# Where the state tails are turned inside a chunk of matmuls, and two neighbours of theirs, in a hybrid decoder trunk on eight cores

## The chip, the cores and the metric

One Trainium2 chip, eight cores, all running the same program on their own share of the tokens; no core talks to another. Each core has TensorE (PE, with PEld for its weight loads), VectorE (DVE), ScalarE (ACT), GpSimd (POOL) and the sync engine (SP). The metric is the device time of the slowest core in microseconds (us).

## The reference

Two layers. Each one normalises x, projects it once to 4352 columns, gives these to three mixers, concatenates, projects back and adds; then a gated FFN with a convolution of width 3 follows. Cut to what the change touches:

```
proj = rmsnorm(x) @ w_in                        # 2048 -> 4352
# A: pooling: trailing mean over 2/4/8/16 rows minus the row, then a 128x128 map per group, times scale
y_pool  = (pooled - u_pool) @ pool_w * pool_scale
# B: short gated convolution (width 3)
y_sconv = gate_b * conv3(gate_c * h_b)
# C: Conformer: GLU, depthwise convolution (width 31), channel RMSNorm, silu
v       = glu_a * sigmoid(glu_g)
y_cconv = silu(rmsnorm(conv31(v) + b))
x = x + concat(y_pool, y_sconv, y_cconv) @ w_out
x = x + (silu(up_c[:, :5632]) * up_c[:, 5632:]) @ w_down
```

Every mixer also returns the last rows of its input (15, 2, 30 and 2 rows for prompts, the same for samples): these are the new states, called tails below.

## The kernel before

Each core holds 1056 prompt columns and 128 sample columns (T = 1184) with channels on the partitions. All work is cut into **chunks** (`chunk`, line 385): one 128-column slice of a weight matrix, fetched by POOL's DMA queue into a ring of five slots, times the whole activation. A chunk of a projection has 16 steps (k = 0 to 15), each of three matmuls (512, 512 and 160 columns, line 397), so 48 matmuls that accumulate into one of two PSUM tensors, pA or pB, in turn. While one is being filled, VectorE or ScalarE empties the other.

Every engine runs its own list of instructions in the order in which the Python code issues them, and waits on semaphores where a dependency asks for it. So the order is written by hand, with two lists:

- `midq`: work put in the middle of the next chunk. Each entry names a step; after that step's three matmuls, its function issues matmuls into the other PSUM tensor. The width-31 convolution (`cconv_pe`, line 685: 96 matmuls on 32-row blocks, then a ScalarE copy with bias, line 431), the pooling product (`pool_mm`, line 830: three matmuls, then a scaled ScalarE copy, line 433) and the sums for norms (line 473) go this way.
- `deferred`: work put at the end of the next chunk. `store_tail` (line 524) puts a tail there: TensorE transposes the tail into one half of pC (line 528), ScalarE copies it to a small buffer and starts its DMA to the output (line 533).

Directly behind some chunks `load_state_T` (line 509) turns the old state of the mixer: one to four transposes into a half of pC (line 514), then a ScalarE copy. Tails and states take the two halves of pC in turn. Two tails and then a state therefore means that the state takes the half of the first tail.

The mixers of a layer come in this order. Six pairs of a **gate chunk** G0 to G5 and a **value chunk** A0 to A5 (Conformer). Then six triples **C, H, B** of the short convolution (gate c, h, gate b), with a pooling chunk **P** ahead of each of the triples 2 to 5: P3, then C2 H2 B2, P2, C3 H3 B3, and so on. After A, H and P chunks two tails are deferred; G, C and P chunks are followed by a state turn. In ten places of a layer (after G1 to G5, C0 and C2 to C5) tails and a state turn meet.

VectorE, in the Conformer part, multiplies the gate chunk by the norm factor, waits for ScalarE's sigmoid, multiplies again, does nine small multiply-adds for the sample columns of the convolution before, multiplies the value chunk (three instructions, the last of 30 columns: they make v and the sources of the tails), in layer 0 builds a taps matrix, and then does 22 more small operations. In the short-convolution part `cc_norm_out` (line 750) normalises the convolution's result in VectorE and issues a silu on ScalarE.

Of the kernel before, what the change touches and what calls it, by code (L numbers as in the profile page):

```python
# [212 lines left out]
def build_program():  # L213
# [79 lines left out]
    E = [Buf(k * EW, EW) for k in range(3)]  # L293
# [25 lines left out]
    def slot(m):  # L319
        return mixR[:, m * T:(m + 1) * T]  # L320
# [4 lines left out]
    def ccf(i):  # L325
        return mixF[:, i * T:(i + 1) * T]
# [9 lines left out]
    def ccres(i):  # L336
        return [("m", 2 * i), ("m", 2 * i + 1)]
# [9 lines left out]
    midq = []  # L347
# [29 lines left out]
    deferred = []  # L377
# [7 lines left out]
    def chunk(src_ap, nk, order, rhs_fn, rhs_res):  # L385

        base, wres = wload(src_ap, nk)
        psn = next_ps()
        ps = PS[psn]
        other = "pB" if psn == "pA" else "pA"  # L390
        mids = midq[:]
        midq.clear()
        pend = deferred[:]
        deferred.clear()
        for j, k in enumerate(order):
            for (c0, n) in BLKS:
                S.op("pe", lambda e, j=j, k=k, c0=c0, n=n: e.matmul(  # L397
                    ps[:, c0:c0 + n], lhsT=wr[:, base + k, :], rhs=rhs_fn(k)[:, c0:c0 + n],
                    start=(j == 0), stop=(j == nk - 1)),
                    reads=wres + rhs_res(k), writes=[psn])  # L400
            for step, fn in mids:
                if j == step:
                    fn(other)
        for f in pend:
            f()
        return psn

    def proj(wd, l, col0):
# [241 lines left out]
    for l in range(DEPTH):  # L650
# [28 lines left out]
        def cconv_pe(psn, i, l=l):  # L679
            ps = PS[psn]  # L680
            wt = slot(2 * i)[:, 0:1024].rearrange("p (a b) -> p a b", b=32)
            for (c0, n) in ((0, 512), (512, 512), (1024, NP - 1024)):
                for q in range(8):
                    for j in range(4):
                        S.op("pe", lambda e, c0=c0, n=n, q=q, j=j: e.matmul(  # L685
                            ps[32 * j:32 * j + 32, c0:c0 + n], lhsT=wt[:, 8 * j + q, :],
                            rhs=XS[j][:, 4 * q + c0:4 * q + c0 + n], start=(q == 0), stop=(q == 7)),
                            reads=slres(2 * i) + slres(12 + j), writes=[psn])
            act(ccf(i)[:, 0:NP], ps[:, 0:NP], AF.Identity, [psn, "vecs"], ccres(i), bias=V(("cb", l), i))
# [21 lines left out]
        for i in range(6):  # L711
            Eb = E[i % 2]
            Ebf = Eb.ap.bitcast(BF16)
            sg = tb[0]
            if i == 0:
                mid_stats()
            elif i > 1:
                midq.append((8, lambda psn, i=i: cconv_pe(psn, i - 2)))
            psn = proj(w_in_d, l, o4 + D_CC + i * 128)
            ps = PS[psn]  # L720
            if i > 1:
                cconv_spread(i - 1, E[(i - 1) % 2])
            pc, cres = load_state_T()
            act(Eb.ap[:, VS:VS + 480], pc, AF.Copy, cres, Eb.part(VS, VS + 608))
            if i == 0 and l > 0:
                act(sg.ap, ps[:, 0:T], AF.Copy, [psn], sg.res)
                dve_tt(sg.ap, sg.ap, R0[:], ALU.mult, sg.res + ["R0"], sg.res)
            else:
                mul_r(sg.ap, ps[:, 0:T], 0, T, psn, sg.res)
            act(sg.ap, sg.ap, AF.Sigmoid, sg.res, sg.res)  # L730
            dve_tt(sg.ap, sg.ap, R0[:], ALU.mult, sg.res + ["R0"], sg.res)
            if i > 0:
                cconv_sample(i - 1, E[(i - 1) % 2], 22, 31)
            if i > 1:
                cconv_sq(i - 2)
            psn = proj(w_in_d, l, o4 + i * 128)
            ps = PS[psn]
            vres = Eb.part(0, VT_P)
            dve_tt(Ebf[:, 30:30 + NP], ps[:, 0:NP], sg.ap[:, 0:NP], ALU.mult, [psn] + sg.res, vres)
            dve_tt(Eb.ap[:, VS + 480:VS + 608], ps[:, NP:T], sg.ap[:, NP:T], ALU.mult, [psn] + sg.res, Eb.part(VS, VS + 608))  # L740
            dve_tt(Eb.ap[:, VT_P:VT_P + 30], ps[:, NP - 30:NP], sg.ap[:, NP - 30:NP], ALU.mult, [psn] + sg.res, Eb.part(VT_P, VT_P + 30))
            if i == 0:
                cconv_spread(0, Eb)
            if l == 0:
                taps_matrix(i)
            store_tail(Eb.ap[:, VT_P:VT_P + 30], 30, Eb.part(VT_P, VT_P + 30), o_cconv_p[l, :, i * 128:(i + 1) * 128])
            store_tail(Eb.ap[:, VS + 480:VS + 608], 128, Eb.part(VS, VS + 608), o_cconv_s[l, 22 * 16:30 * 16, i * 128:(i + 1) * 128])
            cconv_sample(i, Eb, 0, 22)

        def cc_norm_out(i, l=l):  # L750
            yt = E[2]
            dve_stt(yt.ap[:, 0:T], ccf(i), V(("cg", l), i), tb[1].ap, ccres(i) + [("ccs", i)] + tb[1].res + ["vecs"], yt.res,
                    op1=ALU.mult)
            act(slot(2 * i), yt.ap[:, 0:T], AF.Silu, yt.res, ccres(i))


# [37 lines left out]
        def pool_group(g, l=l):  # L794
            kwin = (2, 4, 8, 16)[g]
            E0, E1, E2 = PE_
            psn = proj(w_in_d, l, g * 128)
            zero(E0.ap[:, 0:P_OFF], E0.res)
            ps = PS[psn]
            pc, cres = load_state_T()  # L800
            act(E0.ap[:, PS_OFF:PS_OFF + 240], pc, AF.Copy, cres, E0.res)
            mul_r(E0.ap[:, P_OFF:P_OFF + NP], ps[:, 0:NP], 0, NP, psn, E0.res)
            mul_r(E0.ap[:, PS_OFF + 240:PS_OFF + 368], ps[:, NP:T], NP, T, psn, E0.res)
            store_tail(E0.ap[:, P_OFF + NP - 15:P_OFF + NP], 15, E0.res, o_pool_p[l, :, g * 128:(g + 1) * 128])
            store_tail(E0.ap[:, PS_OFF + 240:PS_OFF + 368], 128, E0.res, o_pool_s[l, 7 * 16:15 * 16, g * 128:(g + 1) * 128])
            cur = E0
            others = [E1, E2]
            sh = 1
            step = 0
            while sh < kwin:  # L810
                nxt = others[step % 2]
                dve_tt(nxt.ap[:, sh:P_OFF + NP], cur.ap[:, sh:P_OFF + NP], cur.ap[:, 0:P_OFF + NP - sh], ALU.add, cur.res, nxt.res)
                dve_tt(nxt.ap[:, PS_OFF + sh * 16:PS_OFF + 368], cur.ap[:, PS_OFF + sh * 16:PS_OFF + 368],
                       cur.ap[:, PS_OFF:PS_OFF + 368 - sh * 16], ALU.add, cur.res, nxt.res)
                cur = nxt
                sh *= 2
                step += 1
            d = slot(kslot[g])
            dr = slres(kslot[g])
            inv = 1.0 / kwin  # L820
            dve_stt(d[:, 0:NP], cur.ap[:, P_OFF:P_OFF + NP], inv, E0.ap[:, P_OFF:P_OFF + NP], cur.res + E0.res, dr, op1=ALU.subtract)
            dve_stt(d[:, NP:T], cur.ap[:, PS_OFF + 240:PS_OFF + 368], inv, E0.ap[:, PS_OFF + 240:PS_OFF + 368],
                    cur.res + E0.res, dr, op1=ALU.subtract)
            dve_tt(f16b.ap, cur.ap[:, P_OFF:P_OFF + 16], cnt[:, g, :], ALU.mult, cur.res + ["cnt"], f16b.res)
            dve_tt(d[:, 0:16], f16b.ap, E0.ap[:, P_OFF:P_OFF + 16], ALU.subtract, f16b.res + E0.res + dr, dr)

            def pool_mm(psn2):
                ps2 = PS[psn2]
                for (c0, n) in BLKS:
                    S.op("pe", lambda e, c0=c0, n=n: e.matmul(ps2[:, c0:c0 + n], lhsT=poolw[:, g, :], rhs=d[:, c0:c0 + n],  # L830
                                                              start=True, stop=True),
                         reads=["poolw"] + dr, writes=[psn2])
                act(d, ps2[:, 0:T], AF.Copy, [psn2, "vecs"], dr, scale=V(("psc", l), g))
            deferred.append(lambda: midq.append((7, pool_mm)))

        sconv(0, after_c=[lambda: cconv_sample(5, E[1], 22, 31), lambda: cconv_sq(4)],
              after_h=[lambda: midq.append((8, lambda psn: cconv_pe(psn, 5)))])
        sconv(1, after_c=[lambda: cconv_sq(5)],
              after_h=[lambda: midq.append((8, lambda psn: csum.finish(psn, tb[1].ap, tb[1].res, 1.0 / D_CC)))])
        pool_group(3)  # L840
        sconv(2, after_c=[lambda: cc_norm_out(0)], after_h=[lambda: cc_norm_out(1)])
        pool_group(2)
        sconv(3, after_c=[lambda: cc_norm_out(2)], after_h=[lambda: cc_norm_out(3)])
        pool_group(1)
        sconv(4, after_c=[lambda: cc_norm_out(4)], after_h=[lambda: cc_norm_out(5)])
        pool_group(0)
        sconv(5)

# [135 lines left out]
    for ti, (src, r0, n, col0) in enumerate(tiles[:8] + tiles[9:] + tiles[8:9]):  # L984
        dst = yp_d if src is xp_d else ys_d
        ps, psn, ck = PS2[ti % 2]
# [116 lines left out]
```

How the kernel before makes its waits and increments, by code:

```python
            def body(eng):  # L137
                for o, waits in zip(self.ops[e], plans[e]):
                    for w in waits:
                        if w[0] == "dma":
                            eng.wait_ge(dma_sems[w[1]], w[2])
                        else:
                            eng.wait_ge(sems[w[1].eng], w[1].mnum)
                    ins = o.fn(eng)
                    if o.is_dma:
                        ins.then_inc(dma_sems[o.dma_sem], 16)
                    elif o.milestone:
                        ins.then_inc(sems[e], 1)
                if e == "sp":
                    for s, v in sorted(final_dma.items()):
                        eng.wait_ge(dma_sems[s], v)
```

## Time and profile before

| | us |
|---|---|
| three runs: median (lowest to highest) | 3327.24 (3119.45 to 3682.45) |
| the profiled execution, own time | 3119.77 |
| its span on the slowest core | 3118.4 |
| spans of the eight cores | 3116.5 to 3118.4 |
| TensorE busy | 3056.9 (98%) |
| VectorE busy | 1810.1 (58%) |
| ScalarE busy | 660.2 (21%) |

"Busy" of TensorE counts overlapping matmuls once, so 98% says that it hardly ever has nothing in flight. The span less the busy time is what waits can cost: 61.5 us. Times in rows are counted from the span's start; layer 0's mixers run from 59 to 385 us, layer 1's from 1572 to 1897 us.

### The profile page before, as it was taken

To read this page: it belongs to the slowest core of one execution; us is meant where nothing else is said; L and a number is where in the kernel's file an instruction comes from. 1 tells how busy PE (TensorE), PEld (TensorE's weight loads), DVE (VectorE), ACT (ScalarE), POOL (GpSimd) and SP (SyncE) were. 2 spreads that over 40 slices of the span, in tenths; PEclk is the share of its full clock that TensorE was granted. 3 is DMA by queue.
4 is the path that set the end of the run, shared out by engine and by line. 5 is a ranking of instruction groups with operands and counts; after the bars stand their busy time and mean duration, and the time that the engine had idled before them with its cause. 6 is when DMAs were issued, how large, how long until landed. Compare 5 with 4: busy or idle time off the path is not lost.

```text
span 3118.4 us, 50342 instructions; the slowest of 8 cores (3116.5 to 3118.4 us)
## 1 busy us (share of the span) xinstructions
PE 3056.9 (98%) x19111; PEld 1632.6 (52%) x19111; DVE 1810.1 (58%) x2716; ACT 660.2 (21%) x802; POOL 463.0 (15%) x430
## 2 busy tenths in 40 slices
PE   6999999999999999999999999999999999999998
PEld 4554555555555555555555455555555555555555
DVE  5776534773565377267777653367536726744754
ACT  4111123220121022022331112232102202201213
POOL 1111111111111111211211111111111111111120
PEclk8999999999999999999999999999999999999999
DMA  9775777777876876786887667777687678768783
GB/s 184 114 97 61 68 69 66 68 65 67 74 72 60 78 69 65 71 74 61 91 105 107 73 66 67 68 65 71 63 76 68 64 70 73 70 61 77 69 111 125
DMA packets 824602, 243.44 MB, mean 78 GB/s; under 512 B 803348, under 2 KB 814988, under 8 KB 821772
## 3 DMA queue, kind: packets, MB, share of 16 engines
q0 software_dynamic: 745632, 191.13, 67.7%
q1 hardware_dynamic: 74448, 47.33, 6.1%
q8 instruction: 154, 2.52, 0.3%
q10 hardware_dynamic: 4284, 1.77, 0.3%
q14 instruction: 84, 0.69, 0.1%
HBM read 403.41 MB, written 17.15 MB: 135 GB/s over the span
## 4 chain that ended last, share of the span: by engine, by line
PE 95%; DVE 2%; DMA 2%; issue 1%; ACT 0%; SPq 0%; DVEq 0%; ACTq 0%
PE pB L397 45%; PE pA L397 45%; PE pB L685 2%; DVE sb_ar L413 1%; DMA sb_mix<-xp 1%; DVE sb_mix L424 1%; DMA o_ffn_s<-sb_ar 0%; PE pB L1003 0%; PE pA L1003 0%; PE pC L514 0%; DMA sb_mix<-xs 0%; PE pC L1003 0%; PE pA L573 0%; PE pA L996 0%; PE pB L996 0%
## 5 line engine op out<-in xcount | busy, mean ns | idle before, releaser
L397 PE MATMUL pA<-sb_hT,sb_wr 128*128 128x512 bf16 (+1 forms) x5856 | 1003.7, 331 | 4.2 <-DVE sb_ar L438 4.2
L397 PE MATMUL pB<-sb_hT,sb_wr 128*128 128x512 bf16 (+1 forms) x5856 | 1001.3, 331 | 5.0 <-ACT sb_mix L433 4.0
L397 PEld LDWEIGHTS pB<-sb_hT,sb_wr 128*128 128x128 bf16 x5856 | 517.8, 98 | 466.1 <-issue 10.2
L397 PEld LDWEIGHTS pA<-sb_hT,sb_wr 128*128 128x128 bf16 x5856 | 516.7, 98 | 463.8 <-issue 6.9
L424 DVE SCALAR_TENSOR_TENSOR sb_ar<-sb_ar,sb_vecs 128x1056 f32<-128x1056 f32 x752 | 612.1, 833 | 163.8 <-ACT sb_ar L433 121.4
L433 ACT ACTIVATE sb_ar<-sb_ar,sb_vecs 128x1056 f32<-128x1056 f32 x352 | 258.5, 782 | 1155.6 <-DVE sb_ar L413 1152.5
L397 PE MATMUL pA<-sb_mix,sb_wr 128*128 128x512 bf16 (+1 forms) x2784 | 479.2, 330 | 0.0
L397 PE MATMUL pB<-sb_mix,sb_wr 128*128 128x512 bf16 (+1 forms) x2784 | 479.2, 330 | 0.0
L370 POOL DMA_DIRECT2D sb_wr<-w_up x176 | 200.9, 1141 | 1138.2 <-PE pA L397 570.8
L397 PEld LDWEIGHTS pB<-sb_mix,sb_wr 128*128 128x128 bf16 x2784 | 245.8, 98 | 219.0
L397 PEld LDWEIGHTS pA<-sb_mix,sb_wr 128*128 128x128 bf16 x2784 | 245.9, 98 | 218.8
L413 DVE TENSOR_TENSOR sb_xT<-pB,sb_xT 128x1184 f32<-128x1184 f32 x88 | 122.4, 1391 | 296.8 <-PE pB L397 296.8
L413 DVE TENSOR_TENSOR sb_xT<-pA,sb_xT 128x1184 f32<-128x1184 f32 x88 | 122.4, 1391 | 290.3 <-PE pA L397 290.3
L370 POOL DMA_DIRECT2D sb_wr<-w_down x144 | 143.9, 1000 | 615.9 <-PE pB L397 328.9
L413 DVE TENSOR_TENSOR sb_ar<-pA,sb_R 128x128 f32<-128x128 f32 (+1 forms) x201 | 153.8, 801 | 117.3 <-ACT sb_ar L435 55.6
L435 ACT ACTIVATE sb_ar<-sb_ar 128x1184 f32<-128x1184 f32 x100 | 119.1, 1191 | 403.7 <-DVE sb_ar L424 393.4
L413 DVE TENSOR_TENSOR sb_ar<-pB,sb_R 128x128 f32<-128x128 f32 (+2 forms) x182 | 137.2, 793 | 74.8 <-PE pB L397 61.4
L370 POOL DMA_DIRECT2D sb_wr<-w_in x68 | 77.7, 1144 | 577.1 <-PE pC L528 246.6
L424 DVE SCALAR_TENSOR_TENSOR sb_mix<-sb_ar,sb_vecs,sb_mix 128x128 f32<-128x128 f32 x360 | 126.3, 351 | 36.6 <-DVE sb_mix L424 0.5
L413 DVE TENSOR_TENSOR sb_mix<-sb_ar 128x1184 bf16<-128x1184 f32 (+1 forms) x98 | 126.6, 1292 | 12.6 <-ACT sb_ar L435 2.8
L908 DVE STREAM_TRANSPOSE sb_ar<-sb_ar 128x32 f32<-128x32 f32 x176 | 37.4, 213 | 132.3 <-DMA o_ffn_s<-sb_ar 81.9
L413 DVE TENSOR_TENSOR sb_ar<-sb_ar 128x1184 f32<-128x1184 f32 (+5 forms) x93 | 108.7, 1169 | 4.7 <-ACT sb_ar L435 0.5
(94 smaller groups left out, 943.5 us busy)
## 6 DMA issues: line engine op xcount, KB each, us to landing
sb_wr<-w_up POOLq DMA_DIRECT2D x176, 512.0 KB, 9.0
sb_wr<-w_in POOLq DMA_DIRECT2D x68, 512.0 KB, 8.0
sb_wr<-w_down POOLq DMA_DIRECT2D x96, 352.0 KB, 6.4
sb_wr<-w_out POOLq DMA_DIRECT2D x32, 512.0 KB, 8.4
sb_mix<-sb_ar SPq DMA_DIRECT2D x192, 67.8 KB, 4.7
sb_mix<-xp SPq DMA_DIRECT2D x8, 1024.0 KB, 15.9
yp<-sb_mix SPq DMA_DIRECT2D x8, 1024.0 KB, 4.7
sb_wr<-w_down POOLq DMA_DIRECT2D x16, 224.0 KB, 7.4
```

The source lines that it names most:

```text
L370: S.op("pool", lambda e: e.dma_start(out=wr[:, base:base + nk, :], in_=src_ap), writes=res, dma=True)
L397: S.op("pe", lambda e, j=j, k=k, c0=c0, n=n: e.matmul(ps[:, c0:c0 + n], lhsT=wr[:, base + k, :], rhs=rhs_fn(k)[:, c0:c0 + n], start=(j == ...
L413: S.op("dve", lambda e: e.tensor_tensor(out=out, in0=in0, in1=in1, op=op), reads=reads, writes=writes)
L424: S.op("dve", lambda e: e.scalar_tensor_tensor(out=out, in0=in0, scalar=s, in1=in1, op0=op0, op1=op1), reads=reads, writes=writes)
L433: S.op("act", lambda e: e.activation(out=out, in_=in_, func=func, scale=scale), reads=reads, writes=writes)
L435: S.op("act", lambda e: e.activation(out=out, in_=in_, func=func), reads=reads, writes=writes)
L685: S.op("pe", lambda e, c0=c0, n=n, q=q, j=j: e.matmul(ps[32 * j:32 * j + 32, c0:c0 + n], lhsT=wt[:, 8 * j + q, :], rhs=XS[j][:, 4 * q + c0 ...
L908: S.op("dve", lambda e, Eb=Eb, ch=ch: e.transpose(out=oT3[:, ch, :], in_=Eb.ap[:, FS_OFF + 128:FS_OFF + 160]), reads=sres, writes=oTX.res)
```

## The change

The tails of a chunk are turned after the eighth step (index 7) of the next chunk, not at its end. The pooling product goes behind step 9 instead of 7, the first of the six wide convolutions (in G2) behind step 10 instead of 8. And in `cc_norm_out` the silu becomes a function of its own, `cc_silu_out`; for the first of each two channel blocks it is issued behind the H chunk and its short convolution instead of ahead of the H chunk.

```diff
@@ chunk
             for step, fn in mids:
                 if j == step:
                     fn(other)
-        for f in pend:
-            f()
+            if j == min(7, nk - 1):
+                for f in pend:
+                    f()
@@ gate chunks
-                midq.append((8, lambda psn, i=i: cconv_pe(psn, i - 2)))
+                midq.append((10 if i == 2 else 8, lambda psn, i=i: cconv_pe(psn, i - 2)))
@@ cc_norm_out
             dve_stt(yt.ap[:, 0:T], ccf(i), ...)
+
+        def cc_silu_out(i):
+            yt = E[2]
             act(slot(2 * i), yt.ap[:, 0:T], AF.Silu, yt.res, ccres(i))
@@ pool_group
-            deferred.append(lambda: midq.append((7, pool_mm)))
+            deferred.append(lambda: midq.append((9, pool_mm)))
@@ the calls, here of triple 2; 3 and 4 alike
-        sconv(2, after_c=[lambda: cc_norm_out(0)], after_h=[lambda: cc_norm_out(1)])
+        sconv(2, after_c=[lambda: cc_norm_out(0)], after_h=[lambda: cc_silu_out(0), lambda: cc_norm_out(1), lambda: cc_silu_out(1)])
```

TensorE (PE), layer 0, the second half of gate chunk G2 before: convolution 0 stands behind step 8, and the two tails (line 528) meet the state turn (line 514) at the end.

```order
173 L397 MATMUL pA<-sb_hT,sb_wr 128x160
174 L685 MATMUL pB<-sb_mix 32x512 x64
175 L685 MATMUL pB<-sb_mix 32x32 x32
176 L397 MATMUL pA<-sb_hT,sb_wr 128x512 x2
...
189 L397 MATMUL pA<-sb_hT,sb_wr 128x160
190 L528 MATMUL pC<-sb_identF,sb_ar 30x128
191 L528 MATMUL pC<-sb_identF,sb_ar 128x128
192 L514 MATMUL pC<-sb_identF,sb_ar 128x120 x4
193 L397 MATMUL pB<-sb_hT,sb_wr 128x512 x2
```

The same stretch in the changed kernel, whose lines behind `chunk` count one more (529 for 528, 686 for 685, 515 for 514).

```order
171 L397 MATMUL pA<-sb_hT,sb_wr 128x160
172 L529 MATMUL pC<-sb_identF,sb_ar 30x128
173 L529 MATMUL pC<-sb_identF,sb_ar 128x128
174 L397 MATMUL pA<-sb_hT,sb_wr 128x512 x2
...
179 L397 MATMUL pA<-sb_hT,sb_wr 128x160
180 L686 MATMUL pB<-sb_mix 32x512 x64
181 L686 MATMUL pB<-sb_mix 32x32 x32
182 L397 MATMUL pA<-sb_hT,sb_wr 128x512 x2
...
191 L397 MATMUL pA<-sb_hT,sb_wr 128x160
192 L515 MATMUL pC<-sb_identF,sb_ar 128x120 x4
193 L397 MATMUL pB<-sb_hT,sb_wr 128x512 x2
```

The tails now stand eight steps ahead of the state turn and, in this chunk, ahead of the convolution, which itself moved two steps back.

ScalarE (ACT), layer 0, around chunk H2 before. Line 433 on sb_mix is the pooling product's copy out of pB; the two rows of line 435 from sb_ar to sb_mix are the silus of blocks 0 and 1.

```order
86 L435 ACTIVATE sb_ar<-pC 128x128
87 L533 DMA o_pool_s<-sb_ar 128x128
88 L435 ACTIVATE sb_ar<-pC 128x32
89 L435 ACTIVATE sb_mix<-sb_ar 128x1184
90 L433 ACTIVATE sb_mix<-pB,sb_vecs 128x1184
91 L435 ACTIVATE sb_mix<-sb_ar 128x1184
92 L435 ACTIVATE sb_ar<-pC 2x128
```

The same place in the changed kernel.

```order
86 L436 ACTIVATE sb_ar<-pC 128x128
87 L534 DMA o_pool_s<-sb_ar 128x128
88 L436 ACTIVATE sb_ar<-pC 128x32
89 L434 ACTIVATE sb_mix<-pB,sb_vecs 128x1184
90 L436 ACTIVATE sb_mix<-sb_ar 128x1184 x2
91 L436 ACTIVATE sb_ar<-pC 2x128
```

The first silu moved from ahead of the pooling product's copy to behind it. The lists of VectorE, POOL and SP keep their instructions and their order.

## Rows read from the trace of the kernel before

**Rows 1.** The page, part 1: busy us (share of the span) and instructions of each engine.
```profile
PE 3056.9 (98%) x19111; PEld 1632.6 (52%) x19111; DVE 1810.1 (58%) x2716; ACT 660.2 (21%) x802; POOL 463.0 (15%) x430
```

**Rows 2.** Waits: engine line waited for: us in total, times, longest us.
```profile
PE pC L514 <- ACT sb_ar L435: 11.9, 20, 0.9
PE pB L397 <- ACT sb_mix L433: 4.0, 2, 2.0
```

**Rows 3.** Timeline, TensorE, end of G2: start us, us, line, operation, [idle before].
```profile
107.55 0.38 PE L528 MATMUL pC<-sb_identF,sb_ar 128*30 128x128 f32 x2
...
109.01 1.17 PE L397 MATMUL pB<-sb_hT,sb_wr 128*128 128x512 bf16 x6
```

**Rows 4.** Timeline, TensorE, a state turn of four transposes alone (end of G0).
```profile
66.41 0.57 PE L514 MATMUL pC<-sb_identF,sb_ar 120*128 120x120 f32 x4
66.82 0.38 PE L397 MATMUL pB<-sb_hT,sb_wr 128*128 128x512 bf16 x1
```

**Rows 5.** Timeline, TensorE, two tails alone, chunk P3, a state turn alone.
```profile
243.07 0.38 PE L528 MATMUL pC<-sb_identF,sb_ar 128*2 128x128 f32 x2
243.29 8.18 PE L397 MATMUL pA<-sb_hT,sb_wr 128*128 128x512 bf16 x48
251.31 0.37 PE L514 MATMUL pC<-sb_identF,sb_ar 120*128 120x120 f32 x2
251.51 0.67 PE L397 MATMUL pB<-sb_hT,sb_wr 128*128 128x512 bf16 x3
```

**Rows 6.** Timeline, TensorE, end of C2 and chunk H2 with the pooling product.
```profile
259.53 0.38 PE L528 MATMUL pC<-sb_identF,sb_ar 128*15 128x128 f32 x2
...
260.62 4.18 PE L397 MATMUL pA<-sb_hT,sb_wr 128*128 128x512 bf16 x24
266.05 0.66 PE L830 MATMUL pB<-sb_mix,sb_poolw 128*128 128x512 bf16 x3 [1.25 <-DVE sb_ar L413]
```

**Rows 7.** Timeline, TensorE, chunk B2 behind it.
```profile
272.72 9.86 PE L397 MATMUL pB<-sb_hT,sb_wr 128*128 128x512 bf16 x48 [2.00 <-ACT sb_mix L433]
```

**Rows 8.** Timeline, ScalarE, the first silu and the pooling product's copy.
```profile
270.14 1.19 ACT L435 ACTIVATE sb_mix<-sb_ar 128x1184 bf16<-128x1184 f32 x1
271.23 1.23 ACT L433 ACTIVATE sb_mix<-pB,sb_vecs 128x1184 bf16<-128x1184 f32 x1
```

**Rows 9.** Stretches: us, busy of PE, PEld, DVE, ACT, POOL, granted clock, DMA share, GB/s.
```profile
97.00:99.00 2.00, 0.07 (x1) 0.09 (x1) 1.43 (x4) 0.00 (x0) 0.00 (x0) 1.00 1.00 81
...
274.00:276.00 2.00, 2.00 (x8) 0.90 (x7) 1.90 (x2) 0.00 (x0) 0.00 (x0) 0.50 1.78 176
```

**Rows 10.** Timeline, TensorE, chunk G2 of layer 0 around convolution 0.
```profile
92.30 4.67 PE L397 MATMUL pA<-sb_hT,sb_wr 128*128 128x512 bf16 x27
98.93 5.18 PE L685 MATMUL pB<-sb_mix 128*32 128x512 bf16 x96 [1.96 <-DVE sb_ar L413]
```

**Rows 11.** Timeline, VectorE, the last multiply of value chunk A1, layer 0.
```profile
98.17 0.19 DVE L413 TENSOR_TENSOR sb_ar<-pB,sb_ar 128x30 f32<-128x30 f32 x1 [0.46 <-DVE sb_ar L413]
```

**Rows 12.** Timeline, TensorE, convolution 1 in G3, layer 0.
```profile
121.63 3.87 PE L685 MATMUL pB<-sb_mix 128*32 128x512 bf16 x96
```

**Rows 13.** Waits of VectorE from 109 to 175 us, layer 0 (G2 to G4).
```profile
DVE sb_ar L413 <- ACT sb_ar L435: 5.8, 3, 2.1
```

**Rows 14.** Timeline, VectorE, the same wait behind gate chunk G5, layer 0.
```profile
178.61 1.39 DVE L413 TENSOR_TENSOR sb_ar<-sb_ar,sb_R 128x1184 f32<-128x1184 f32 x1 [1.39 <-ACT sb_ar L435]
```

**Rows 15.** Timeline, VectorE, the multiplies of value chunk A1, layer 1.
```profile
1609.86 1.94 DVE L413 TENSOR_TENSOR sb_ar<-pB,sb_ar 128x1056 bf16<-128x1056 f32 x3
```

**Rows 16.** Timeline, TensorE, layer 1, start of G2 and of A2.
```profile
1607.57 4.67 PE L397 MATMUL pA<-sb_hT,sb_wr 128*128 128x512 bf16 x27
...
1622.45 0.88 PE L397 MATMUL pB<-sb_hT,sb_wr 128*128 128x512 bf16 x4
```

**Rows 17.** Timeline, VectorE, the multiplies of H0, layer 0.
```profile
207.26 1.45 DVE L413 TENSOR_TENSOR sb_ar<-pB,sb_ar 128x1056 f32<-128x1056 f32 x2
```

**Rows 18.** Timeline, TensorE, start of B0, layer 0.
```profile
205.38 4.67 PE L397 MATMUL pA<-sb_hT,sb_wr 128*128 128x512 bf16 x27
```

More of the change, by code:

```diff
@@ L840, in build_program @@
         pool_group(3)
-        sconv(2, after_c=[lambda: cc_norm_out(0)], after_h=[lambda: cc_norm_out(1)])
+        sconv(2, after_c=[lambda: cc_norm_out(0)], after_h=[lambda: cc_silu_out(0), lambda: cc_norm_out(1), lambda: cc_silu_out(1)])
         pool_group(2)
-        sconv(3, after_c=[lambda: cc_norm_out(2)], after_h=[lambda: cc_norm_out(3)])
+        sconv(3, after_c=[lambda: cc_norm_out(2)], after_h=[lambda: cc_silu_out(2), lambda: cc_norm_out(3), lambda: cc_silu_out(3)])
         pool_group(1)
-        sconv(4, after_c=[lambda: cc_norm_out(4)], after_h=[lambda: cc_norm_out(5)])
+        sconv(4, after_c=[lambda: cc_norm_out(4)], after_h=[lambda: cc_silu_out(4), lambda: cc_norm_out(5), lambda: cc_silu_out(5)])
         pool_group(0)
```

## The prediction

> **What bounds the kernel now.** I read part 1 of the page first: TensorE is busy 3056.9 us of 3118.4 [rows 1]. Nothing that the other engines do can gain unless it takes away a wait of TensorE, and all its idle time is 61.5 us. So the second view is TensorE's waits. The change touches one group that is wholly in the mixers, 20 waits of 11.9 us in all: the state turn (line 514) stands until ScalarE has copied a tail out of pC. A second one is 2 waits of 4.0 us for the pooling product's copy [rows 2]. The third view is the timeline at one place of each kind, and the fourth is VectorE's, since it makes what the moved transposes read. The reader should see in it how late VectorE already is.
>
> All sums are made against the profiled execution's own 3119.77 us. The three runs shown have their lowest at 3119.45, beside it; their median of 3327.24 is not explained by any row here, and the forecast is for an execution like the profiled one. A measurement of this kernel can tell about 2% from no change, 62 us, which is as much as all of TensorE's idle time.
>
> **(a) Tails in mid-chunk: 20 meetings of tails and state turn.** At the end of G2 it takes 1.46 us from the first tail to the next chunk (107.55 to 109.01) [rows 3]. What must remain of it is the work: 0.22 us for two tails where nothing waits (243.07 to 243.29) [rows 5], and 0.41 us for a state turn of four transposes (66.41 to 66.82) [rows 4]. Saved: 0.83. At the end of C2, 1.09 us (259.53 to 260.62) [rows 6] less 0.22 and less 0.20 for a short state turn (251.31 to 251.51) [rows 5] is 0.67. A layer has five of the first kind (G1 to G5) and five of the second (C0, C2 to C5): (5 x 0.83 + 5 x 0.67) x 2 = **15.0 us**, if no tail has to wait in its new place. By the wait alone it would be the 11.9 us of [rows 2]; I take 15.0, because the difference of start times also has the restart in it. The tails' two transposes cost 0.22 us in the middle as at the end: they add columns and take no PSUM from the running chunk. The 12 tails after H chunks meet no state turn and bring nothing by themselves. ScalarE's list gets the two copies and two DMA issues of a tail half a chunk earlier, ahead of the copy of the convolution. They are over well before the convolution is, whose 96 matmuls alone take 3.87 us [rows 12].
>
> **(b) Pooling product later, silu behind it.** In H2 the product waits 1.25 us for VectorE and starts at 266.05 [rows 6]. Then ScalarE does the silu at 270.14 and only behind it the product's copy, to 272.46 [rows 8], and B2, which needs pB, starts at 272.72 after a wait of 2.00 [rows 7]. VectorE's list does not change, so the product still starts at 266.05. But behind it stand six steps and not eight. A step is 8.02/16 = 0.50 us (243.29 to 251.31) [rows 5]. With the product's own 0.50 the next chunk starts at 266.05 + 0.50 + 3.00 = 269.55. The copy, now ahead of the silu, ends at about 266.71 + 0.2 + 1.23 = 268.1, so B2 doesn't wait. It starts 3.17 us earlier, of which 0.67 is in (a): 2.50. B2 itself took 9.86 us where a chunk takes 8.18 [rows 5, 7]: the granted clock stands at 0.50, the 1.2 GHz level, right after TensorE stood for 1.25 and then 2.00 us [rows 9]. Without the 2.00 I expect no fall: 1.68. Together 4.18, in both layers ([rows 2] count two such waits): **8.4 us**. In the triples 3 and 4 the same order has no wait to remove, and nothing is gained.
>
> The silu, moved behind the H chunk, is on time: the next user of its buffer is VectorE's second `cc_norm_out`, which stands behind this triple's whole short convolution. The tails of H2 now queue behind the second silu on ScalarE, but the next that need their half of pC stand at P2's end, more than a chunk of 8 us later.
>
> **(c) What VectorE takes back.** In its new place a tail stands 4.0 us (8 steps) into the next chunk, and TensorE works in order: if the source isn't there, the whole chunk stands. In G2 of layer 0 the chunk starts at 92.30 [rows 10], 91.5 after one gain of 0.8, so the tail is reached at 95.5. Its source is ready at 98.36 [rows 11]: TensorE stands 2.9 to 3.0 us. Before it stood 1.96 us there, at the convolution [rows 10]. That convolution then took 5.18 us where the next takes 3.87 [rows 10, 12]; behind step 10 I expect 3.87, for its waits can be passed while three steps run. VectorE is busy without a break from here on, so in layer 0 TensorE can gain no more than VectorE does. VectorE gains where the state copy, behind the tail copies on ScalarE, delayed the sigmoid: three waits of 5.8 us in all [rows 13] against 1.39 each where it didn't [rows 14], 5.8 - 4.17 = 1.6. To this come 0.5 at B0, whose eighth step is reached at 205.38 + 4.01 = 209.4 with the source ready at 208.7, and about 0.2 for semaphores [rows 17, 18], and the tails' 0.22, already done at that point. Layer 0 keeps 2.3 of the 4.8 that (a) counts for G1 to G5 and C0: **-2.5 us**.
>
> In layer 1 VectorE has no taps to build and falls behind once. The tail in G2 waits until 1611.80 + 0.2 = 1612.0 [rows 15]. Then follow 0.22, three steps, the convolution, five steps and the state turn: 1612.0 + 0.22 + 1.50 + 3.87 + 2.50 + 0.41 = 1620.5, against A2's start at 1622.45 [rows 16]: 1.95. With three more at 0.83 and C0's 0.67 it is 5.1, less about 0.4 for short waits at G4 and G5: 4.7 of 4.8: **-0.1 us**. Moving the first convolution is thus worth its share here and is hidden in layer 0.
>
> Sum: 15.0 + 8.4 - 2.6 = 20.8, and 3119.77 - 20.8 = **3099 us**, 0.7% faster. No tail changes POOL's or SP's list. Weights arrive ahead of need: none of TensorE's waits outside the start names them.
>
> **The rivals.**
> *The clock falls at the new wait in G2.* A stand of 1.96 us there left the granted clock at 1.00 (97 to 99 us) [rows 9, 10]; 1.25 and 2.00 within 7 us did not. The new wait, 2.9 us in layer 0 and about 1.3 in layer 1 (1612.0 less 1607.57 - 0.83 + 4.01), lies between. If it falls in both layers, with the price of B2's [rows 7] it is 2 x 1.68 = 3.4: 3102.4 us. Layer 0's could hide behind VectorE, so 3101 is possible too. [...] Chance 0.15.
> *VectorE takes back everything in the first twelve meetings.* For it: VectorE is the later one at every G chunk of layer 0. Against it: layer 1. Then 8 x 0.67 + 8.4 = 13.8 remain: 3106.0 us. Chance 0.12.
> *Nothing changes.* The state turn could still wait, for a copy stuck on ScalarE, and (b)'s wait could stay. That is 3119.8. Against it: the copies now have 4 us. Chance 0.05.
> *Slower.* The tails wait in all twelve G2 to G5, C0 and B0. The price of one is its extra lateness and, if the clock falls, 1.68. It decides from 20.8/12 = 1.7 us a place on. With 1.75 of lateness and a fall at each, 12 x 3.43 = 41.2: 3119.8 - 20.8 + 41.2 = 3140 us. For it: the margin of VectorE is small, 0.5 us at B0. Against it: VectorE's lateness doesn't grow with TensorE's gains, as a wait resets it. Chance 0.06.
> *Better.* If VectorE takes back nothing, 3096.4; if moreover the twelve convolutions, which lie between 3.87 and 5.18, lose half of the difference, 12 x 0.65 = 7.8 more: 3088.6. Chance 0.07.
>
> The forecast's own chance is 0.55, with 3095 to 3103 as its range. The range from the better case to the one without a gain, with 2 us of spread, is **3088 to 3121**; what it leaves out is the slower case and what I haven't thought of. Faster by over 2% would be under 3057, for which the idle time hardly suffices: 0.03. Slower by over 2%, over 3182: 0.02. Within 2%: 0.95.
>
> **What would show it.** (a) right: the 20 waits of line 515 for ScalarE are gone, and 0.41 or 0.20 us stand between chunk and chunk. (b) right: no wait of B2 in either layer, its 48 matmuls in 8.18, clock 1.00 there. (c) right: TensorE waits at line 529 for VectorE about 3 us in G2 of layer 0 and about 1.3 in layer 1, and below 1 us in G4, G5, C0 and B0 of layer 0; B0 of layer 0 ends some 2.3 us earlier, and B0 of layer 1 some 13.9: 2.3, then 4 x 0.67 and 4.18 in layer 0's triples, then 4.7. The forecast is wrong if VectorE reaches the A multiplies later than before, if the state copy on ScalarE doesn't come earlier, or if the tails cost more than 0.22 us a pair.

## The result and the profile after

| | before | changed |
|---|---|---|
| median, us (lowest to highest), five runs each | 3266.99 (3119.45 to 3682.45) | 3101.41 (3099.78 to 3228.16) |
| the profiled execution, own time, us | 3119.77 | 3100.45 |
| spans of the eight cores, us | 3116.5 to 3118.4 | 3096.3 to 3099.1 |

The ratio of the times is **0.9938, 95% interval 0.9914 to 0.9962**. Executions in which one die ran at a lower granted clock are left out of it; they are why the median of before stands so high. 0.6% faster is a small gain, but the interval excludes no change. The profiled execution is 19.3 us shorter where 20.8 was forecast, and 3100.45 stands beside 3099.

The page's part 1 of the changed kernel, under [rows 1]:

```profile
PE 3048.7 (98%) x19111; PEld 1630.5 (53%) x19111; DVE 1815.6 (59%) x2716; ACT 660.4 (21%) x802; POOL 463.0 (15%) x430
```

TensorE's idle time (span less busy time) went from 61.5 to 50.4 us, and its busy time fell by 8.2 with the same number of instructions. The 8.2 are not less work: the same matmuls count for longer when they run at half the granted clock or start further apart. On core 7 the two B2 chunks take 3.4 us less together, and the six wide convolutions of layer 1 take 25.6 us where they took 27.2; the rest is not divided here. All rows below are of core 7, the core on which the rows of before were read; the page is core 0's.

TensorE's waits, changed kernel (engine line waited for: us in total, times, longest us), beside [rows 2]:

```profile
PE pC L529 <- DVE sb_ar L414: 5.4, 4, 2.9
PE pB L834 <- DVE sb_ar L414: 1.5, 2, 0.9
```

The 20 waits of the state turn (now line 515) and the two of the chunk behind the pooling product are gone. In place of the first stand four waits of the tails for VectorE: 2.95 us in G2 of layer 0 and 1.57 in G2 of layer 1 (forecast 2.9 to 3.0 and about 1.3), and 0.23 and 0.66 in G5 and C0 of layer 0. Part (c) also had short ones in G4 and B0; they did not come. Timeline of TensorE, changed kernel, chunk G2 of layer 0 (start us, us, line, operation, [idle before]), beside [rows 3, 10]:

```profile
91.70 4.17 PE L397 MATMUL pA<-sb_hT,sb_wr 128*128 128x512 bf16 x24
98.82 0.43 PE L529 MATMUL pC<-sb_identF,sb_ar 128*30 128x128 f32 x2 [2.95 <-DVE sb_ar L414]
99.08 2.29 PE L397 MATMUL pA<-sb_hT,sb_wr 128*128 128x512 bf16 x9
101.31 4.88 PE L686 MATMUL pB<-sb_mix 128*32 128x512 bf16 x96
106.11 2.68 PE L397 MATMUL pA<-sb_hT,sb_wr 128*128 128x512 bf16 x15
108.63 0.58 PE L515 MATMUL pC<-sb_identF,sb_ar 120*128 120x120 f32 x4
109.04 8.18 PE L397 MATMUL pB<-sb_hT,sb_wr 128*128 128x512 bf16 x48
```

The tails wait 2.95 us (forecast 2.9 to 3.0), and 0.41 us stand between G2 and A2 (108.63 to 109.04) where there were 1.46. But convolution 0 takes 4.88 and not 3.87, and the first three steps, 2.23 us instead of 1.50, are slow too. Stretches of that place (busy time of PE, PEld, DVE, ACT and POOL, granted clock, DMA share, GB/s), beside [rows 9]:

```profile
97.00:99.00 2.00, 0.18 (x2) 0.18 (x3) 1.43 (x4) 0.00 (x0) 0.00 (x0) 1.00 0.90 88
99.00:101.00 2.00, 2.00 (x10) 0.97 (x10) 1.69 (x5) 0.55 (x2) 0.00 (x0) 0.74 0.07 12
101.00:103.00 2.00, 2.00 (x22) 0.63 (x24) 1.58 (x5) 0.00 (x0) 0.00 (x0) 0.50 0.15 41
105.00:107.00 2.00, 2.00 (x57) 1.11 (x50) 1.51 (x5) 0.54 (x1) 0.00 (x0) 1.00 0.00 0
```

The granted clock fell to 0.50, the 1.2 GHz level, right behind the wait. It did so on all eight cores of this execution, in layer 0 alone. Layer 1, timeline of TensorE in G2, beside [rows 16]:

```profile
1603.98 0.42 PE L529 MATMUL pC<-sb_identF,sb_ar 128*30 128x128 f32 x2 [1.57 <-DVE sb_ar L414]
1604.25 1.67 PE L397 MATMUL pA<-sb_hT,sb_wr 128*128 128x512 bf16 x9
1605.84 3.95 PE L686 MATMUL pB<-sb_mix 128*32 128x512 bf16 x96
```

Here 1.57 us of waiting brought no fall, and the convolution takes 3.95. The pooling product and chunk B2, timeline of TensorE, beside [rows 6 to 8]:

```profile
258.57 5.18 PE L397 MATMUL pA<-sb_hT,sb_wr 128*128 128x512 bf16 x30
264.67 0.66 PE L834 MATMUL pB<-sb_mix,sb_poolw 128*128 128x512 bf16 x3 [0.91 <-DVE sb_ar L414]
265.17 3.17 PE L397 MATMUL pA<-sb_hT,sb_wr 128*128 128x512 bf16 x18
268.17 4.17 PE L397 MATMUL pB<-sb_hT,sb_wr 128*128 128x512 bf16 x24
272.18 0.38 PE L529 MATMUL pC<-sb_identF,sb_ar 128*2 128x128 f32 x2
```
The copy and the first silu on ScalarE:

```profile
265.43 1.25 ACT L434 ACTIVATE sb_mix<-pB,sb_vecs 128x1184 bf16<-128x1184 f32 x1 [2.65 <-PE pB L834]
268.75 1.19 ACT L436 ACTIVATE sb_mix<-sb_ar 128x1184 bf16<-128x1184 f32 x1
```

The copy of pB now ends at 266.68, the silu stands behind it, and B2 starts at 268.17 without a wait and at full clock: 24 matmuls in 4.17 us.

VectorE's waits for ScalarE from 107 to 175 us, changed kernel, beside [rows 13]:

```profile
DVE sb_ar L414 <- ACT sb_ar L436: 4.2, 3, 1.4
```

That is three times 1.39 instead of 5.8 in all: the 1.6 us of part (c).

**Where the time went, stage by stage.** For this table I took the start of a chunk less the start of A0 of its layer, on the six cores whose matmul records are complete, and the median of them; the numbers are us against the kernel before. It frees the comparison from the start of the program, where cores differ by about 1 us (A0 begins at 67.03 on core 7 and at 67.88 on core 0); that is why 20.3 us from A0 on are 19.3 in the own time. "From A0 on" below means the last row, the start of the program's last chunk less the start of layer 0's A0. The columns are explained with the experiments.

| start of | changed | tails alone | silu alone | product at 7 | convolution 0 at 8 | tails at 11 | early taps | silu early |
|---|---|---|---|---|---|---|---|---|
| A2, layer 0 | -0.2 | +0.3 | 0.0 | -0.2 | +0.1 | -1.1 | -3.1 | -0.2 |
| C1, layer 0 | -1.8 | -1.3 | 0.0 | -1.7 | -1.6 | -1.6 | -7.1 | -1.7 |
| H2, layer 0 | -2.3 | -1.9 | 0.0 | -2.3 | -2.1 | -2.2 | -7.7 | -2.3 |
| B2, layer 0 | -4.8 | -1.2 | -2.1 | -3.8 | -4.6 | -4.7 | -10.1 | -1.6 |
| P2, layer 0 | -6.4 | -2.8 | -3.7 | -5.4 | -6.2 | -6.3 | -11.8 | -3.2 |
| out, layer 0 | -8.3 | -4.0 | -3.8 | -7.2 | -8.1 | -8.2 | -13.6 | -4.3 |
| C1, layer 1 | -5.7 | -4.8 | -0.3 | -5.6 | -4.8 | -5.7 | -4.7 | -5.6 |
| H2, layer 1 | -6.2 | -5.4 | -0.3 | -6.2 | -5.4 | -6.2 | -5.2 | -6.2 |
| B2, layer 1 | -8.7 | -4.7 | -2.5 | -7.7 | -7.9 | -8.8 | -7.7 | -5.5 |
| P2, layer 1 | -10.4 | -6.4 | -4.1 | -9.3 | -9.5 | -10.4 | -9.4 | -5.6 |
| out, layer 1 | -12.2 | -7.5 | -4.2 | -11.1 | -11.4 | -12.3 | -11.2 | -6.7 |
| the last chunk of the program, from A0 of layer 0 | -20.3 | -11.2 | -7.8 | -18.2 | -19.2 | -20.3 | -24.3 | -9.4 |

### The profile page after: what moved, and what is told of

Read it like the earlier page. It is cut to its first block, busy times and chain, and to the rows that moved or that the text cites. A ratio compares the mean times of both kernels' runs of the same rounds, so it can differ in the third digit from the quotient of the medians.

```text
span 3099.1 us, 50368 instructions; the slowest of 8 cores (3096.3 to 3099.1 us)
## 1 busy us (share of the span) xinstructions
PE 3048.7 (98%) x19111; PEld 1630.5 (53%) x19111; DVE 1815.6 (59%) x2716; ACT 660.4 (21%) x802; POOL 463.0 (15%) x430
## 4 chain that ended last, share of the span: by engine, by line
PE 93%; DVE 3%; DMA 2%; issue 2%; SPq 1%; ACT 0%; DVEq 0%; ACTq 0%
PE pB L397 44%; PE pA L397 44%; PE pB L686 2%; DVE sb_ar L414 1%; DVE sb_mix L425 1%; DMA sb_mix<-xp 1%; DMA o_ffn_s<-sb_ar 1%; SPq L676 1%; PE pB L1007 0%; PE pA L1007 0%; DMA sb_mix<-sb_ar 0%; PE pC L1007 0%; PE pA L1000 0%; PE pC L529 0%; PE pB L1000 0%
## 5 line engine op out<-in xcount | busy, mean ns | idle before, releaser
L436 ACT ACTIVATE sb_ar<-sb_xT 128x1184 f32<-128x1184 f32 x48 | 57.3, 1193 | 246.1 <-DVE sb_xT L414 246.1
```

Source lines behind the costliest of these rows:

```text
L436: S.op("act", lambda e: e.activation(out=out, in_=in_, func=func), reads=reads, writes=writes)
```

## The experiments

An execution's own time is given first. The kernel before took 3122.41 us on the chip of experiments 1 to 4 and 3122.46 on that of 5, 7 and 8; experiments 6 and 9 ran together on a third chip. Figures from A0 on are those of the table.

**1. The tails alone.** The kernel before with

```diff
-        for f in pend:
-            f()
+            if j == min(7, nk - 1):
+                for f in pend:
+                    f()
```

> Of the change only the tails in mid-chunk (after step 8); convolution 0, pooling product and silus as before. Theory (VectorE sets when the pooling product of H2 can start, so what the meeting at C2 saves is waited away again there): 9.7 us less than the kernel before: 1.7 in layer 0 up to C1, 4.3 in layer 1 up to C1 (5.65 measured with the whole change, less 1.3 for convolution 0's own waits, which stand uncovered again right behind the tail's wait), 3 x 0.6 in each layer for C3 to C5. The product in H2 waits 1.8 us instead of 1.25, B2 still 2.0 and at the 1.2 GHz level. Rival (the parts add up, each meeting brings its 0.6): 10.9 us less, product's wait 1.25.

3110.0 us, -11.2 from A0 on. That is near the 10.9 of the rival, but by another way: the waits below are those of the theory, and what makes the gain larger than its 9.7 is the clock. Timeline of TensorE, H2 and B2 of layer 0:

```profile
257.95 4.18 PE L397 MATMUL pA<-sb_hT,sb_wr 128*128 128x512 bf16 x24
264.05 0.66 PE L831 MATMUL pB<-sb_mix,sb_poolw 128*128 128x512 bf16 x3 [1.92 <-DVE sb_ar L414]
264.55 4.17 PE L397 MATMUL pA<-sb_hT,sb_wr 128*128 128x512 bf16 x24
270.72 4.17 PE L397 MATMUL pB<-sb_hT,sb_wr 128*128 128x512 bf16 x24 [2.00 <-ACT sb_mix L434]
```

Its waits for the product's copy, over the whole program:

```profile
PE pB L397 <- ACT sb_mix L434: 5.1, 4, 2.0
```

What C2's meeting saves, the product gives back by waiting 1.92 us instead of 1.25: a stage behind the saving is tied to VectorE. The two waits of 2.00 at B2 are still there, and two of 0.55 have come at B3. What I did not expect is the clock: in this core it stayed at 1.00 behind both waits, and by the median of the cores B2's chunk is 1.6 us shorter in each layer. Neither the theory nor the rival had counted these 3.2 us.

**2. The silu alone.** The kernel before with the silu issued behind the H chunk; triples 3 and 4 alike.

```diff
+        def cc_silu_out(i):
+            yt = E[2]
             act(slot(2 * i), yt.ap[:, 0:T], AF.Silu, ...)
-        sconv(2, ..., after_h=[lambda: cc_norm_out(1)])
+        sconv(2, ..., after_h=[lambda: cc_silu_out(0), lambda: cc_norm_out(1), lambda: cc_silu_out(1)])
```

> Of the change only the silus of blocks 0, 2 and 4 issued behind the H chunk. Theory (the queue order on ScalarE alone made B2 wait, and the clock fell because TensorE stood 1.25 and 2.00 us in short order): product starts at the same time, its copy ends some 2.2 us earlier, B2 doesn't wait and stays at 2.4 GHz: 2 x (2.0 + 1.7) = 7.4 us less than the kernel before. Rival (the 1.25 us wait by itself lets the clock fall): B2 doesn't wait but still takes 9.86: 4.0 us less. Other rival (silu later makes VectorE's second norm late): nothing or slower, with a wait of line 424 for ScalarE.

3113.9 us, -7.8. B2 starts without a wait and takes 8.18 on all cores, and that alone is 2.1 to 2.2 and 1.6 us in each layer. This edit alone brings 7.8 where part (b) as a whole was given 8.4.

**3. The later product alone.** The kernel before with

```diff
-            deferred.append(lambda: midq.append((7, pool_mm)))
+            deferred.append(lambda: midq.append((9, pool_mm)))
```

> Of the change only the pooling product behind step 9 instead of 7. Theory (the copy stands behind the silu on ScalarE, so B2's start is set by VectorE's norm, the silu and the copy, at the same time as before): no change, 0 us; the product waits 0.2 us instead of 1.25, B2 waits 3.0 instead of 2.0, and its clock falls as before. Rival (the product's place alone sets B2's start): 2 x 1.0 = 2 us less.

3121.13 us; from A0 on +1.2, and all of that stands before A2, ahead of any pooling product. TensorE's waits for the copy:

```profile
PE pB L397 <- ACT sb_mix L433: 6.0, 2, 3.0
```

Two steps later, the product waits less and B2 1.0 longer: while the silu stands ahead of the copy on ScalarE, the move buys nothing. The +1.2 is the granted clock at G2: behind the same wait of 1.96 us it fell on six of the eight cores here and on four in the kernel before, and a core on which it fell starts C1 1.0 to 1.4 us later in both.

**4. The product back behind step 7.** The changed kernel with that one number undone.

> The changed kernel with the pooling product back behind step 7. Theory: VectorE sets the product's start, so two steps more stand behind it: 2 x 1.0 = 2.0 us more than the changed kernel, 17.7 less than the kernel before by the mean of the cores; the wait at the product is 1.9 us. The clock may fall at it (1.7 more each, 3.4). Rival (the place doesn't matter, since the copy is in time anyway): no difference to the changed kernel, 19.7 less than before.

3101.92 us; from A0 on 2.1 above the changed kernel (1.0 in each layer, at H2 to B2). The two products wait 3.5 us in all instead of 1.5. So the later product is worth 0 alone and 2.1 with the rest of the change. Its 1.0 a layer are the two steps by which its wait gets shorter (1.92 to 0.91 us). The wait behind step 7 would have been long enough for that without C2's saving too (1.25 us in experiment 2), so I take it that the silu's move is what lets it count; no run has these two edits without the tails.

**5. The silu ahead of the H chunk again.** The changed kernel with

```diff
-        sconv(2, after_c=[lambda: cc_norm_out(0)], after_h=[lambda: cc_silu_out(0), lambda: cc_norm_out(1), lambda: cc_silu_out(1)])
+        sconv(2, after_c=[lambda: cc_norm_out(0), lambda: cc_silu_out(0)], after_h=[lambda: cc_norm_out(1), lambda: cc_silu_out(1)])
```

and triples 3 and 4 alike.

> The changed kernel with the silus of blocks 0, 2 and 4 back ahead of the H chunk; tails in mid-chunk and product behind step 9 stay. Theory (the copy of the product stands behind the silu, which VectorE's norm sets): B2 waits about 3.0 us and starts when it would in the kernel before, less what was gained by C2; what C2's meeting saved (0.6) is lost too: 3.1 us more in each layer, and 1.7 more in each where the clock falls: 6.2 to 9.6 us more than the changed kernel. In the run with the tails alone the clock did not fall at B2 in spite of 1.92 and 2.00 us of waiting, so I expect no fall or one. Rival (with the product later the silu is out of its way): no difference.

3110.74 us; from A0 on 10.9 above the changed kernel, over the expected 6.2 to 9.6. TensorE's waits for the copy:

```profile
PE pB L397 <- ACT sb_mix L434: 7.1, 4, 3.0
```

Four waits, not two: 3.0 at B2 in each layer and 0.55 at B3, as in experiment 1, where C3's saving runs into the copy; I had left triple 3 out. With B2 3.2 us and B3 another 0.7 later, the waits are 7.8 us in the two layers. The clock comes on top: it fell behind the 3.0 us at nine of sixteen places (eight cores, two layers), and at two of them it stayed down twice as long, so that B2 took 11.2 us. The remaining 1.5 us, by the median of the cores, stand in layer 1's FFN, where TensorE waited 1.24 us for VectorE on core 0 and 1.82 and 1.32 on core 1 and the changed kernel does not; why only there stays open.

**6. Convolution 0 back behind step 8.** The changed kernel with `(8, ...)` for `(10 if i == 2 else 8, ...)`.

> The changed kernel with the first wide convolution behind step 8 again, one step behind the tails. Theory, from the difference between the tails alone and the changed kernel (0.4 us in layer 0 and 0.8 in layer 1 at C1): 1.2 to 1.3 us slower than the changed kernel, about 3103; convolution 0 takes about 1 us longer than 3.87 in layer 1, and C1 starts 0.4 later in layer 0 and 0.8 in layer 1. Rival, as the prediction had it: in layer 0 nothing, for VectorE hides it, and in layer 1 the whole 1.3 us of the waits in front of the convolution. Second rival: the three steps between tails and convolution buy nothing, 0.0 in both.

1.1 us slower from A0 on (-19.2 against -20.3): 0.2 in layer 0 and 0.8 in layer 1. The own time of this one execution, 3099.41, does not show it: it lies among those of the changed kernel on that chip (3098.2 to 3100.0), whose start differs by as much. Timeline of TensorE, layer 1, G2:

```profile
1603.38 0.42 PE L529 MATMUL pC<-sb_identF,sb_ar 128*30 128x128 f32 x2 [1.58 <-DVE sb_ar L414]
1603.64 0.67 PE L397 MATMUL pA<-sb_hT,sb_wr 128*128 128x512 bf16 x3
1604.23 4.87 PE L686 MATMUL pB<-sb_mix 128*32 128x512 bf16 x96
```

One step behind the tails the convolution takes 4.87, three steps behind them 3.95, and on all eight cores it is 4.87 to 4.92 against 3.91 to 3.95. The tails' wait is the same. It is not that the convolution's sources come late. On core 7 they are 16 DMAs, issued from 1583.3 to 1593.5 us, that land 2.1 to 6.6 us after their issue, so by 1600.1, and the convolution starts at 1604.23. But TensorE has to pass a semaphore wait for each, up to four ahead of one matmul, and the weight loads of its first matmuls (timeline of PEld) stand one by one:

```profile
1604.23 0.23 PEld L686 LDWEIGHTS pB<-sb_mix 128*32 128x32 bf16 x2 [0.28 <-issue]
1604.81 0.09 PEld L686 LDWEIGHTS pB<-sb_mix 128*32 128x32 bf16 x1 [0.35 <-issue]
1605.26 0.80 PEld L686 LDWEIGHTS pB<-sb_mix 128*32 128x32 bf16 x20 [0.35 <-issue]
```

In the changed kernel the same place reads:

```profile
1605.84 1.20 PEld L686 LDWEIGHTS pB<-sb_mix 128*32 128x32 bf16 x27 [0.28 <-issue]
```

The matmuls that follow the first start 0.17, 0.44 and 0.44 us after one another with one step in between. With three steps all but the last few waits stand ahead of the steps' own matmuls and are passed while these run. So, as I read the trace, waits that have long been met cost 0.9 us here when they stand right in front of the matmuls, as the prediction had it ("its waits can be passed while three steps run").

**7. Taps matrices built earlier.** The changed kernel; VectorE builds the six of layer 0 ahead of its first gate multiply, where it is idle, and not one in each value chunk.

```diff
             ps = PS[psn]
+            if i == 0 and l == 0:
+                for k in range(6):
+                    taps_matrix(k)
...
-            if l == 0:
-                taps_matrix(i)
```

> The changed kernel with all six taps matrices of layer 0 built by VectorE between its first chunk's work and the first gate multiply, where it stands idle 10 to 11 us, and not one per value chunk. Theory (in layer 0 VectorE's own work takes back what the tails' new place saves): TensorE's waits at line 529 in G4, G5, C0 of layer 0 go, the one in G2 falls from 2.9 to about 1.7 us, and C1 of layer 0 starts some 5.5 us earlier against the kernel before, as in layer 1, instead of 1.8: 3.7 us less than the changed kernel. Rival (what layer 0 lacks is the clock fall and the stand in G2 themselves): at most 1.2 us less, and waits of the same size remain from G4 on.

3096.97 us; from A0 on 4.0 below the changed kernel. Timeline of TensorE, G2 of layer 0:

```profile
97.57 0.43 PE L529 MATMUL pC<-sb_identF,sb_ar 128*30 128x128 f32 x2 [1.58 <-DVE sb_ar L414]
97.84 1.67 PE L397 MATMUL pA<-sb_hT,sb_wr 128*128 128x512 bf16 x9
99.43 3.95 PE L686 MATMUL pB<-sb_mix 128*32 128x512 bf16 x96
```

C1 of layer 0 stands at -7.1 instead of -1.8: with VectorE no longer busy without a break, the six meetings keep what part (a) counts for them, and more. The rival, that only the stand and the clock in G2 were missing, allowed 1.2 us at most. That shows what took it back. In layer 1, which has no edit, 1.0 is lost at C1; in both profiles of this version VectorE stood 0.46 us between two multiply-adds behind A0 there (core 7), and the wait at G2 grew from 1.57 to 1.9 to 2.0. Why it stood I can't say.

**8. Tails behind step 11, in the changed kernel and with early taps.** `min(7, nk - 1)` becomes `min(11, nk - 1)`.

> The changed kernel with the tails turned after step 12 (index 11) instead of 8. Theory (in layer 1 the tail's wait of 1.57 us in G2 is real loss, in layer 0 VectorE sets the time whatever the tail does): about 1.3 us less than the changed kernel, all of it in layer 1 (A2 some 3.0 earlier than in the kernel before instead of 1.8); layer 0 at C1 within 0.5 of the changed kernel, although the clock may not fall in G2. Rival (two microseconds are too few for ScalarE's copies, so the state turn waits again): waits at line 515 for ScalarE come back, up to 0.5 us at each of 20, 10 us more. Other rival (the clock fall in G2 of layer 0 costs its whole 1.0 us in conv 0): layer 0 gains 1.0 too.

> Both: taps matrices of layer 0 built early and tails after step 12. Theory: the two add, since they act in different places once VectorE isn't the limit: 3.7 in layer 0 by the taps, and 1.3 in each layer by the tails: 6.3 us less than the changed kernel, 26.6 less than the kernel before from A0 on. Rival (they take away the same wait): not more than early_taps alone, 3.7.

3102.4 us and, from A0 on, -20.3, the same as the changed kernel; with early taps 3096.3 us and -24.3, the same as early taps. The waits of the tails are gone in both, and no state turn waits again. Timeline of TensorE, tails behind step 11, layer 0:

```profile
93.27 5.67 PE L397 MATMUL pA<-sb_hT,sb_wr 128*128 128x512 bf16 x33
100.70 6.60 PE L686 MATMUL pB<-sb_mix 128*32 128x512 bf16 x96 [1.76 <-DVE sb_ar L414]
```

The wait moved on to the next instruction that needs VectorE, the convolution, and its semaphore waits then stand uncovered again: 6.60 us here, where the clock fell too, and 5.16 at full clock in layer 1, behind a wait of 0.40. I had priced the removed wait and not the next one.

**9. Early taps and the changed kernel, five rounds each on one chip.**

> The changed kernel with the six taps matrices of layer 0 built ahead of VectorE's first gate multiply; now with an interval. Theory: the 4.0 us that its trace has less than the changed kernel's come from work taken out of VectorE's busy stretch and are there in every execution: about 3097 us where the kernel before takes 3122, a ratio near 0.992, and the interval lies below that of the changed kernel timed beside it (0.9935). Rival: the gain is the luck of the granted clock in one execution (the clock fell at G2 in some executions and not in others): then both ratios agree within their intervals.

> The changed kernel itself, timed beside the version with early taps on the same chip. Theory: ratio 0.9935 against the kernel before, 3101.5 to 3102 us, 4 us above the version with early taps. Rival (luck of the clock): the same time as the version with early taps.

Early taps: 0.9914 of before (0.9885 to 0.9943); changed: 0.9924 (0.9895 to 0.9953). The intervals overlap, which I had not expected; they carry the scatter of the kernel before (3118.6 to 3138.7). The times of the two versions don't overlap: 3095.7 to 3096.6 in four executions against 3098.2 to 3100.0 in five, 3 us. The stage tables of these executions repeat those of the earlier profiles within 0.1 us (-24.4 and -20.3). Early taps is the fastest version here, with the tails behind step 7 or, by its one profile, behind step 11.

## Why the prediction was right, and where it was not

**What can be told from no change: wrong.** The prediction says that "a measurement of this kernel can tell about 2% from no change, 62 us", and puts 0.95 on a result that can't be told from none. The times on which the ratio rests lie within 3 us of each other in either kernel (3119.45 and 3121.43 before, 3099.78 to 3102.75 changed), and the interval is 0.24% to either side. So 0.6% can be told, and what the working gave in us, 0.7% faster, is a faster kernel. The step that failed is this size of the scatter, 62 us where 3 were measured: it rested on no row, and the lowest of the three times shown, 3119.45, lies 0.3 us beside the profiled 3119.77. Experiment 9 has more of it in the kernel before (one time 20 us above the others), and its intervals of 0.3% to either side still exclude no change. The sum itself, 20.8 us, came to 19.3.

**(a), 15.0 us: right in kind and size.** A meeting of two tails and a state turn of four gave 0.82 (forecast 0.83), a short one 0.60 (0.67), the first one of layer 1 1.25 (0.83). The state turn waits nowhere. Why the first of layer 1 gave more stays open.

**(b), 8.4 us: right, and partly luck of the core.** B2 starts 2.50 earlier by itself in both layers, and the chunk is 1.6 to 1.7 shorter: 8.3. Experiments 2 to 4 don't add up to it, and need not: 7.8 for the silu alone, nothing for the product alone, and 2.1 that the two steps of the product are worth in the changed kernel. Once C2's meeting is shorter the product stands 0.67 us longer in each layer, so 1.3 of their sum is lost. The 1.68 of the clock was read on core 7, where it had fallen in both layers. At six of the sixteen places of the kernel before it had not, and there B2's chunk had nothing to give back (8.2 us before and after).

**(c), -2.6 us: right in sum, by two errors that partly cancel.** Layer 0 kept 1.8 (forecast 2.3) at C1, layer 1 kept 5.7 (forecast 4.7). In layer 0 the last convolution, in B0, took 0.4 longer than before. In layer 1 A2 starts 1.8 earlier (forecast 1.95): the 0.4 that the first meeting gave more were waited away again at G2's tail, 1.57 us instead of about 1.3. The gain is behind it, 3.9 from A2 to C1 where 2.8 were forecast: the waits that I had expected at G4 and G5 did not come (0.4), the other five convolutions took 0.4 less in all, and 0.3 I can't place. That VectorE is what takes it back was argued from layer 1's rows; experiment 7 shows it.

**Convolution 0: the forecast of 3.87 us was wrong in layer 0** (4.88, the clock fell ahead of it) **and near in layer 1** (3.95). Its later step is worth 0.8 in layer 1 and 0.2 in layer 0 (experiment 6), so "hidden in layer 0" was nearly right.

**The rival of the clock at G2 was half right.** "A stand of 1.96 us there left the granted clock at 1.00" was read on core 7. The other cores of the same execution say otherwise; timeline of core 1, kernel before, where [rows 10] has 5.18:

```profile
99.48 6.21 PE L685 MATMUL pB<-sb_mix 128*32 128x512 bf16 x96 [1.96 <-DVE sb_ar L413]
```
The stretch from 101 to 103 us there:

```profile
101.00:103.00 2.00, 2.00 (x24) 0.79 (x20) 1.58 (x5) 0.00 (x0) 0.00 (x0) 0.51 0.05 11
```

Four of its eight cores fell there, and these start C1 1.0 to 1.4 us later than the others: in the kernel before the price stays. Behind the changed kernel's 2.95 us all eight fall, in layer 0 alone. There the rival's price of 1.68 did not come about, because VectorE sets the pace behind it, as the prediction allowed. With the tails behind step 11 three cores fell at G2 and five did not: those three start A2 1.4 us later and A4 at the same time (83.97 against 84.00 us after A0). The section "HAM oscillation" of the Trainium skill's page "TensorE: Matmul & The Clock Gate" tells of a kernel whose TensorE waits some 3 to 5 us for a DMA between its groups of matmuls. In that section of the Trainium skill each next group starts at the low clock. No wait in the mixers here is longer than 3.0 us. These runs show the same at 2.95 us, on 48 of 48 cores, but also behind waits of 1.8 to 2.0 us on some cores, and behind 1.6 us on none.

## What to carry to other kernels

Before pricing the removal of a wait, follow the engine that the work behind it needs: moved work finds the next late producer, and a wait that goes from one instruction comes back at the next one (experiments 1 and 8). Two edits on one wait are not a sum: the product's move was worth 0 us alone and 2.1 with the silu and the tails moved, so try each alone and each undone. Count the semaphore waits ahead of an instruction too: waits that have been met still take time when nothing runs in front of them (experiment 6). And look at every core of an execution, not at the page's one, before saying what the clock does behind a wait of a few us.

## What the runs showed of the hardware

The same wait in the same execution lowers the clock on one core and not on its neighbour. Chunk B2 of layer 1 in the kernel before, timeline of core 3:

```profile
1785.97 8.17 PE L397 MATMUL pB<-sb_hT,sb_wr 128*128 128x512 bf16 x48 [2.00 <-ACT sb_mix L433]
```
Its stretch from 1786 to 1788 us:

```profile
1786.00:1788.00 2.00, 2.00 (x13) 1.05 (x14) 1.80 (x2) 0.00 (x0) 0.00 (x0) 1.00 0.06 4
```

And core 7, timeline:

```profile
1785.05 9.85 PE L397 MATMUL pB<-sb_hT,sb_wr 128*128 128x512 bf16 x48 [2.00 <-ACT sb_mix L433]
```
Its stretch:

```profile
1786.00:1788.00 2.00, 2.00 (x9) 0.88 (x8) 1.90 (x2) 0.00 (x0) 0.00 (x0) 0.50 0.90 80
```

A fall costs this chunk 1.68 us each time in the kernel before, and 1.4 to 1.7 in experiments 3 and 5 (2.9 where it lasted twice as long). Counted over all eight cores of the profiled executions:

| place | wait there, us | kernels | cores that fell |
|---|---|---|---|
| G2, at the tails, layer 1 | 1.6 | changed (both profiles), 1, 4, 5, 6 | 0 of 48 |
| G2, at the tails, layer 0 | 1.6 | early taps (both profiles) | 0 of 16 |
| G2, layer 0, at the convolution | 1.8 | 8 (tails behind step 11) | 3 of 8 |
| G2, layer 0, at the convolution | 1.96 | before, 2, 3 | 13 of 24 |
| H2, layer 0, at the product | 1.92 | 1, 4 | 0 of 16 |
| G2, layer 0, at the tails | 2.95 | changed (both profiles), 1, 4, 5, 6 | 48 of 48 |
| G2, layer 1, at the tails | 1.9 to 2.0 | early taps (both profiles) | 3 of 16 |
| B2, both layers, behind a product that waited | 2.00 | before | 10 of 16 |
| the same, product waiting longer (1.92 in layer 0, 1.55 in layer 1) | 2.00 | 1 | 1 of 16 |
| B2, both layers | 3.0 | 3 and 5 | 23 of 32 |

The clock falls more often behind longer waits, but the length alone doesn't decide: 1.96 us at G2 gives 13 of 24 and 1.92 at the product none of 16, 2.00 us at B2 gives 10 of 16 in one kernel and 1 of 16 in another, and 3.0 us is not sure either. What else decides stays open. For a metric that takes the slowest of eight cores, I expect a fall on half of them to count nearly as one on all, unless another engine sets the pace behind it; no run tests this by itself.
